# Latent stream: products of x times the gain, with the norm's factor applied as they leave PSUM

### What does this kernel compute?

```python
def half_ffn(x, shift, scale, gate, g, w_gate, w_up, w_down):
    h = rmsnorm(x, g) * (1 + scale) + shift
    return x + 0.5 * gate * swiglu(h, w_gate, w_up, w_down)      # swiglu: (silu(h@w_gate) * (h@w_up)) @ w_down

for layer in range(2):
    x_l = half_ffn(x_l, ...)
    h_l = rmsnorm(x_l, norm_g[layer, 1]) * (1 + mod_l[:, 4]) + mod_l[:, 3]
    y_l = fourier_na_mixer(h_l, ...) if layer == 0 else mla_mixer(h_l, ...)
    x_l = x_l + mod_l[:, 5] * y_l
    x_l = half_ffn(x_l, ...)
return rmsnorm(x_l, final_g)
```

### What was edited?

`rsqrt(mean(x*x)) * (x*gain) @ W + shift @ W` takes the place of `(rsqrt(mean(x*x)) * x * gain + shift) @ W`: the factor belongs to a token, which is a column of the product. The operand is `x*gain` (256 columns) with the shift as two more columns (`SX = S + 2`), split into high (`act_lat_high`) and low (`dve_lat_low`), as soon as a tile's residual is done. DVE multiplies each product by the factor as it leaves PSUM (`tg`, `tu`; `rsx` holds ones in the two columns), and the shift's column is added as a bias or scalar of the next operation. The sum of the last square stands behind the second unit's high parts. The operand has two sets of buffers. In the stage of the neighbourhood attention the values come as tiles of channels (`abt`, in place of the four `abv` units) and are turned by TensorE; the order of weight units is queries, values, keys. The four first weight units are split at the end of the expert stage, and several tiles lie at other addresses.

```diff
+SX = S + 2
+                    if L == DEPTH - 1 and Q >= QUADS - 2:
+                        for s in range(2):
+                            act_high(act, 2 * (Q - QUADS + 2) + s)
...
+        def act_lat_high(act, n, k):
+            L, j = NORMS[n]
+            if k == 0:
+                act.activation(high[n][:, :, S:SX], mods[:, L, 3 * j * KD:(3 * j + 1) * KD, :], ACT.Copy).then_inc(l_sh, 1)
+            if n:
+                act.wait_ge(l_res, 8 * (n - 1) + k + 1)
+            act.activation(high[n][:, k, 0:S], hT[:, k, :], ACT.Copy, scale=gA[:, L, j, k, LAT:LAT + 1]).then_inc(l_h, 1)
+        def dve_lat_low(dve, n, k):
...
+            dve.scalar_tensor_tensor(out=low[n][:, k, 0:S], in0=hT[:, k, :], scalar=gA[:, L, j, k, LAT:LAT + 1],
+                                     in1=high[n][:, k, 0:S], op0=ALU.mult, op1=ALU.subtract).then_inc(l_l, 1)
-        def act_lat_h(act, n):
-        def dve_lat_apply(dve, n):
...
+        def pe_first_units(pe, n, units):
+            pe.wait_ge(l_sh, n + 1)
+            for i, (u, out) in enumerate(units):
+                pe.wait_ge(w_low, u + 1)
+                for k in range(KD):
+                    cols = slice(k * P, (k + 1) * P)
+                    pe.wait_ge(l_h, 8 * n + k + 1)
+                    pe.matmul(out, wr[:, u % SPLIT, cols], high[n][:, k, :], start=(k == 0), stop=False)
+                    pe.matmul(out, wl[:, u % SPLIT, cols], high[n][:, k, :], start=False, stop=False)
+                if n == 0 and i >= 2:
+                    for k in range(4 * (i - 2), 4 * (i - 1)):
+                        pe_lat_stat(pe, n, k)
+                if n and i == 1:
+                    pe_lat_stat(pe, n, 7)
...
             for m in range(KF):                       # DVE in an FFN
+                dve.wait_ge(sp_used, s0 + 2 * m + 1)
...
+                dve.tensor_tensor(tg[:, m % 2, :], bank[m % 2][:, 0:SX], rsx[:, :], ALU.mult).then_inc(l_tg, 1)
+                if m:
+                    f_product(m - 1)
                 dve_low(dve, s0 + 2 * m + 4)
+                if m:
+                    f_low(m - 1)
                 dve.wait_ge(sp_used, s0 + 2 * m + 2)
...
-                dve.tensor_tensor(ft[:, m % 2, :], sg[:, m % 2, :], bank[2 + m % 2][:, 0:S], ALU.mult).then_inc(l_f, 1)
+                dve.tensor_tensor(tu[:, m % 2, :], bank[2 + m % 2][:, 0:SX], rsx[:, :], ALU.mult).then_inc(l_tu, 1)
                 dve_low(dve, s0 + 2 * m + 5)
...
             for d in range(23):                       # DVE in the down products
+                ready = [m for m in range(KD) if last_unit(m) + 1 == d]
+                for m in ready:
+                    dve_residual(dve, n, m)
                 if d < (18 if F == 3 else 22):
                     dve_low(dve, s0 + 48 + d)
-                for m in range(KD):
-                    if last_unit(m) + 1 == d:
-                        dve_residual(dve, n, m)
+                if F < 3:
+                    for m in ready:
+                        dve_lat_low(dve, n + 1, m)
...
+            for t in range(4, 16):                    # TensorE, neighbourhood attention
+                pe.wait_ge(ab_t, t - 3)
+                pe_normed_unit(pe, 1, LAB_U + t, bank[t % 4][:, 0:SX])
+            pe.wait_ge(ab_ev, 12 + 12)
+            for b in range(NB):
+                for c in range(4):
+                    last = pe.transpose(bank[4 + b][:, c * P:(c + 1) * P], lab_vT[:, c, b * P:(b + 1) * P], ident[:])
+                last.then_inc(ab_vt, 1)
```

More of the change, by code:

```diff
@@ L188, in program @@
         block1 = ExitStack()
+        qkT = sb(block1, "qkT", [P, 24, S])
+        xc = sb(block1, "xc", [P, KD, S])
         x = sb(block1, "x", [P, NB, D])
@@ L1449, in vector @@
                         dve_norm_scale(dve, z + 2, [0])
+                    if L == DEPTH - 1 and Q >= QUADS - 2:
+                        for s in range(2):
+                            dve_low(dve, 2 * (Q - QUADS + 2) + s)
                     if Q == QUADS - 1:
@@ L1489, in act_lat_square @@
             act.activation(sqb[:, k % 4, :], hT[:, k, :], ACT.Square).then_inc(l_sq, 1)
+        def act_lat_high(act, n, k):
[6 more added lines that the diff above has]
+        def dve_lat_low(dve, n, k):
+            L, j = NORMS[n]
+            if k == 0:
+                dve.wait_ge(l_sh, n + 1)
+                dve.tensor_tensor(low[n][:, :, S:SX], mods[:, L, 3 * j * KD:(3 * j + 1) * KD, :], high[n][:, :, S:SX],
+                                  ALU.subtract).then_inc(l_shl, 1)
+            dve.wait_ge(l_h, 8 * n + k + 1)
+            if n:
+                dve.wait_ge(l_res, 8 * (n - 1) + k + 1)
+            dve.scalar_tensor_tensor(out=low[n][:, k, 0:S], in0=hT[:, k, :], scalar=gA[:, L, j, k, LAT:LAT + 1],
+                                     in1=high[n][:, k, 0:S], op0=ALU.mult, op1=ALU.subtract).then_inc(l_l, 1)
         def act_lat_root(act, n):
@@ L1493, in act_lat_root @@
             act.activation(rs[:, 3, :], bank[6][:, 0:S], ACT.Sqrt, bias=half[:, 2:3]).then_inc(l_root, 1)
-        def act_lat_h(act, n):
[L1496 to L1501, removed]
         def dve_lat_rstd(dve, n):
             dve.wait_ge(l_root, n + 1)
-            dve.reciprocal(rs[:, 0, :], rs[:, 3, :]).then_inc(l_rs, 1)
+            dve.reciprocal(rsx[:, 0:S], rs[:, 3, :]).then_inc(l_rs, 1)
             dve.wait_ge(l_rs, n + 1)
-        def dve_lat_apply(dve, n):
[L1510 to L1519, removed]
         def dve_residual(dve, R, m):
@@ L1559, in pe_units_three, with pe_normed_unit, pe_unit_three @@
                     pe.wait_ge(l_h, 8 * n + k + 1)
-                    pe.matmul(out, wr[:, u % SPLIT, cols], hr[:, k, :], start=(k == 0), stop=False)
-                    pe.matmul(out, wl[:, u % SPLIT, cols], hr[:, k, :], start=False, stop=False)
-            for u, out, _, _ in units:
+                    pe.matmul(out, wr[:, u % SPLIT, cols], high[n][:, k, :], start=(k == 0), stop=False)
[5 more added lines that the diff above has]
+                    pe_lat_stat(pe, n, 7)
+            pe.wait_ge(l_shl, n + 1)
+            for u, out in units:
                 for k in range(KD):
                     pe.wait_ge(l_l, 8 * n + k + 1)
-                    last = pe.matmul(out, wr[:, u % SPLIT, k * P:(k + 1) * P], hl[:, k, :], start=False, stop=(k == KD - 1))
+                    last = pe.matmul(out, wr[:, u % SPLIT, k * P:(k + 1) * P], low[n][:, k, :], start=False, stop=(k == KD - 1))
                 last.then_inc(sp_used, 1)
-        def pe_unit_three(pe, u, out, high, low):
+        def pe_normed_unit(pe, n, u, out):
+            pe_unit_three(pe, u, out, [high[n][:, k, :] for k in range(KD)], [low[n][:, k, :] for k in range(KD)])
+        def pe_unit_three(pe, u, out, a_high, a_low):
             pe.wait_ge(w_low, u + 1)
             for k in range(KD):
-                last = pe_three(pe, out, u, k, high[k], low[k], k == 0, k == KD - 1)
+                last = pe_three(pe, out, u, k, a_high[k], a_low[k], k == 0, k == KD - 1)
             last.then_inc(sp_used, 1)
@@ L1575, in pe_ffn @@
             n, s0 = FFN_NORM[F], S0[F]
-            pe_units_three(pe, n, [(s0 + t, bank[2 * (t % 2) + t // 2][:, 0:S], None, 0) for t in range(4)])
+            pe_first_units(pe, n, [(s0 + t, bank[2 * (t % 2) + t // 2][:, 0:SX]) for t in range(4)])
             for t in range(4, 44):
                 m = t // 2
-                pe.wait_ge(l_f if t % 2 else l_si, KF * F + m - 1)
-                pe_unit_three(pe, s0 + t, bank[2 * (t % 2) + m % 2][:, 0:S], [hr[:, k, :] for k in range(KD)],
-                              [hl[:, k, :] for k in range(KD)])
+                pe.wait_ge(l_tu if t % 2 else l_tg, KF * F + m - 1)
+                pe_normed_unit(pe, n, s0 + t, bank[2 * (t % 2) + m % 2][:, 0:SX])
             for d in range(22):
@@ L1594, in pe_ffn, with f_high @@
                         pe_lat_stat(pe, n + 1, m)
-            for m in range(KD):
-                if last_unit(m) + 2 > 21:
-                    pe_lat_stat(pe, n + 1, m)
+            if F == 3:
+                pe_lat_stat(pe, 6, 7)
         def act_ffn(act, F):
             n, s0 = FFN_NORM[F], S0[F]
[L1601 to L1604, removed]
+            def f_high(m):
+                act.wait_ge(l_f, KF * F + m + 1)
+                act.activation(fr[:, m, :], ft[:, m % 2, :], ACT.Copy).then_inc(l_fr, 1)
+            act_lat_root(act, n)
             for m in range(KF):
-                act.wait_ge(sp_used, s0 + 2 * m + 1)
+                act_high(act, s0 + 2 * m + 4)
+                act.wait_ge(l_tg, KF * F + m + 1)
                 if m >= 2:
                     act.wait_ge(l_f, KF * F + m - 1)
-                act.activation(sg[:, m % 2, :], bank[m % 2][:, 0:S], ACT.Silu).then_inc(l_si, 1)
-                act_high(act, s0 + 2 * m + 4)
+                act.activation(sg[:, m % 2, :], tg[:, m % 2, 0:S], ACT.Silu, bias=tg[:, m % 2, S:S + 1]).then_inc(l_si, 1)
+                if m:
+                    f_high(m - 1)
```

(166 more changed lines are left out.)

39 lines of the change are left out of this document (19 added, 20 removed).

### Where does the old version spend its time?

How to read it: one execution, slowest core, us unless ns; L and a number is a source line. 1 busy time by engine, 2 the same in 40 slices (tenths; PEclk the granted TensorE clock), 3 DMA queues, 4 the chain that set the end, 5 groups by cost and what they waited for, 6 DMA issues and landing times. The chain is left out here.

```text
span 3415.5 us, 42952 instructions
## 1 busy us (share of the span) xinstructions
PE 3038.6 (89%) x15684; PEld 2411.6 (71%) x15684; DVE 2343.4 (69%) x4681; ACT 993.0 (29%) x1993; POOL 1279.7 (37%) x1177
## 2 busy tenths in 40 slices
PE   7998899887777899879989799959999999989998
PEld 5876556655544587657667576729987998986898
DVE  7786988876656777799897766676544555545554
ACT  2312322210231231231211100034445444435443
POOL 1113777777667211267766776650000000000000
PEclk9999999999999899989999899979999999999999
DMA  9677999999999866799999999985561554542352
GB/s 381 221 245 271 378 409 404 408 409 407 379 343 385 323 229 230 261 371 409 408 394 409 387 409 409 409 313 180 182 202 56 162 183 150 188 145 93 110 187 93
DMA packets 271841, 984.60 MB, mean 288 GB/s; under 512 B 31424, under 2 KB 33216, under 8 KB 271376
## 3 DMA queue, kind: packets, MB, share of 16 engines
q0 software_dynamic: 168512, 616.97, 46.6%
q1 hardware_dynamic: 102256, 361.75, 30.4%
q10 hardware_dynamic: 864, 3.15, 0.3%
HBM read 980.69 MB, written 1.05 MB: 287 GB/s over the span
## 5 line engine op out<-in xcount | busy, mean ns | idle before, releaser
L263 PE MATMUL bank<-hT,ring 128*128 128x256 f32 x3872 | 883.7, 387 | 24.2 <-ACT hT L842 15.4
L263 PEld LDWEIGHTS bank<-hT,ring 128*128 128x128 f32 x3872 | 749.4, 195 | 166.7 <-issue 36.4
L387 POOL DMA_INDIRECT gring<-in_expert_v,idx x512 | 609.0, 1189 | 271.2 <-issue 152.8
L387 POOL DMA_INDIRECT gring<-in_expert_u,idx x512 | 591.4, 1155 | 287.3 <-issue 148.6
L506 PE MATMUL bank<-gring,dg 128*128 128x512 f32 x1008 | 525.1, 666 | 162.7 <-DMA gring<-in_expert_v,idx 150.6
L1542 DVE TENSOR_TENSOR wl<-ring,wr 128x1024 fp32r<-128x1024 f32 x309 | 378.0, 1225 | 418.2 <-ACT wr L1537 418.2
L1247 DVE CUSTOM_DVE_ANT_0 gring<-gring,t_tok 128x1024 f32<-128x1024 f32 x512 | 603.8, 1224 | 45.9 <-DMA gring<-in_expert_u,idx 35.6
L1218 DVE SCALAR_TENSOR_TENSOR x<-gring,wts,x 128x1024 f32<-128x1024 f32 x260 | 334.0, 1285 | 244.4 <-DMA gring<-in_expert_v,idx 182.3
L506 PEld LDWEIGHTS bank<-gring,dg 128*128 128x128 f32 x1008 | 206.7, 213 | 417.7 <-issue 378.8
L1546 PE MATMUL bank<-hr,wr 128*128 128x256 f32 x1448 | 407.9, 282 | 0.9 <-DVE hl L1936 0.7
L1547 PE MATMUL bank<-hl,wr 128*128 128x256 f32 x1448 | 404.4, 279 | 0.0
(11 more groups left out here) (319 smaller groups left out, 3880.2 us busy)
## 6 DMA issues: line engine op xcount, KB each, us to landing
ring<-in_stream SPq DMA_DIRECT2D x679, 512.0 KB
t_tok<-in_ada POOLq DMA_DIRECT2D x72, 512.0 KB, 5.7
gring<-in_ada POOLq DMA_DIRECT2D x72, 512.0 KB, 5.6
gring<-in_expert_u,idx POOLq DMA_INDIRECT x512
gring<-in_expert_v,idx POOLq DMA_INDIRECT x512
na_bias_sb<-in_na_bias POOLq DMA_DIRECT2D x1, 4096.0 KB, 17.0
x<-in_x SPq DMA_DIRECT2D x2, 512.0 KB, 7.6
gs<-in_cond ACTq DMA_DIRECT2D x2, 512.0 KB, 4.8
```

The lines of the kernel that those rows point to most:

```text
L263: last = pe.matmul(out, w[:, k * P:(k + 1) * P], act_T[:, k, :], start=(k == 0), stop=(k == KD - 1))
L387: pool.indirect_dma_start(out=gring[:, N % GR, :], out_offset=None, in_=table, in_offset=bass.IndirectOffsetOnAxis(ap=idx[:, b, 4 * (Q % 3 ...
```

### What were the times without the change?

| | |
|---|---|
| median of 3 runs | 3403.47 us (3400.01 to 3403.59) |
| the profiled execution's own time | 3417.33 us |
| its span in the trace | 3415.5 us |
| TensorE matmul busy (share of span) | 3038.6 us (89%) |
| TensorE weight load busy | 2411.6 us (71%) |
| VectorE (DVE) busy | 2343.4 us (69%) |
| ScalarE (ACT) busy | 993.0 us (29%) |
| matmuls of the stage from 2320 to 2500 us | TensorE busy 177.07 of 180 us, granted clock 1.00 of full speed |
| around the second norm, 2500 to 2560 us | TensorE busy 53.66 of 60 us, granted clock 0.91 |
| first matmul on a normalised tile | at 2311.3 us |
| one multiply by gain and factor, 128x256 (line 1514) | 0.48 us on DVE |
| the reciprocal of a norm, 128x256 (line 1505) | 1.75 us on DVE |

### What was predicted before the run?

The prediction took TensorE to set the pace in the latent stream, losing time at the norms. Its terms, 46 + 8 - 5 - 8, gave about 40 us gained: 3364 us, between 3350 and 3384.

### What happened to the run time?

Change in run time: -1.1%.

The changed kernel takes 3367.44 us (median of 4 runs, 3363.67 to 3369.94) against 3403.53 us (4 runs, 3400.01 to 3409.77): a ratio of 0.9891, 95% interval 0.9874 to 0.9908, about 36 us less.

The account below looks back on a forecast made before the run.

Parts of the forecast that it names:

- The change takes the factor off that path: Latent stream's norms: sums, root and reciprocal run beside the first four units, removing most of 50.7 us of TensorE waits.
- 3 to 6 us stay: Latent stream: of the 50.7 us of waits, this much remains at the final norm and in small waits inside stages.
- what still stands ahead of the last residual: After each FFN: a rounding copy of 1.06 us and a subtraction of 1.23 us; 5 us added back.
- 8 to 11 us of waits: Latent stream: 3 to 6 us at the final norm and inside stages, plus 5 us added back after the FFNs.
- The stop it worked out at an FFN's end: After each FFN: 3.3 us until the last residual and new product are done, against 1.65 us of first-unit products meanwhile.
- The slow spacing: After norm stops: some 22 products 0.21 us apart instead of 0.12, about 2 us a norm; some 8 us come back.
- The price of 258 columns: About 4,700 products widened from 256 columns: 0.9 ns each by columns, 4 us in all.
- What the transposes and the longer evacuations cost: Ahead of the attention: transposes for the values and a longer evacuation cost 2 us.
- The strongest way to slower: 258-wide products with unaligned rows cost a tenth more: 4,700 times 12 ns, 56 us, ending near 3418 us; slower overall 0.07.

### Why was the prediction right, and where its reasons were not?

The main cause, as measured: TensorE hardly stops any more in the latent stream (waits for squares and operands of 10.6 us instead of 50.7), and two parts of the change did this, in about equal shares. One is the overlap, by which the first four units run on x times the gain while the sum, root and reciprocal are made. With the wait for the reciprocal put back in front of them the kernel took 3407.0 us, and nothing of the gain was left. The other is the order, by which residual and square come ahead of the split of the next weights. Alone, on the kernel before, it gave 18 of the 36 us (3386.3 us); taken out of the changed kernel it cost 18 us (a ratio to before of 0.9945 instead of 0.9891), so that the overlap by itself keeps the other 18. The traces of the latent stream alone put the order at 21 and 25 of 40 us.

- **The time.** Forecast were 3364 us and about 40 us gained; the kernel took 3367.4 us, 36 us less. From the last root ahead of the latent stream on, the traces differ by 40.3 us, of which some 4 us may belong to the long execution that was profiled of the kernel before.
- **The step that failed: "The change takes the factor off that path".** The prediction put nearly all of the 50.7 us of waits for squares and normalised tiles down to that. Of the 25.9 us for squares, 16.3 us went with the order alone, with the factor still on the path. Most of them, 13 us, were not waits between stages but 27 of about 0.5 us inside the down products, where a square stood behind a rounding of 1.06 us and a residual behind a subtraction of 1.23 us; the prediction let 3 to 6 us stay for such small waits and the final norm together. Another 4.6 us were at the two norms behind the output products. The diff moved these lines; the prediction spoke of them only as what still stands ahead of the last residual. The change contains both, so the waits' total came out all the same; as far as the reason given goes, that was luck.
- **What stays.** It let 8 to 11 us of waits stay; the changed kernel waits 10.6 us for squares and operands. The stop it worked out at an FFN's end, 3.3 us against 1.65 us of products, was seen at the second norm as 1.28 us.
- **The slow spacing.** Some 8 us were to come back, and about 9 did. In the trace of before, 139 products of the latent stream follow each other some 0.21 us apart at a granted clock of 0.50, which costs 13 us; in that of the changed kernel 45 do, which costs 4 us. Behind the five later norms of the changed kernel the granted clock is 1.00 throughout; with the reciprocal waited for it is 0.50 again at each. At the first norm, ahead of which TensorE still idles, it starts at 0.50 after the change too.
- **The price of 258 columns.** Forecast were 4 us, by the number of columns, 0.9 ns a product. The two columns cost 1.2 ns: without them the kernel was 7 us faster, 5 to 6 us of it by this. A second part stood in no term: with 256 columns the same products still ran 1.1 ns slower than before, and the down products, which the change does not widen, 0.9 ns slower. In all, the up products of the four FFNs take 9.2 us longer than before (460.1 instead of 450.9 us) and the down products about 2 us. This is the term that was mis-sized: about 11 us instead of 4.
- **The sum as the traces have it.** Waits 40 us less, slow spacing 9 us less, products 11 us more: 38 us, against 40.3 us. What the transposes and the longer evacuations cost is within what this leaves open. In the trace, the stretch from one norm's first low parts to the next's fell by 9 to 10 us over an FFN, but by 4.3 us over the neighbourhood attention and 3.4 us over the MLA. The first norm gave nothing that lasted: its first low parts come 3.0 us sooner after the last root, and the slower products of that FFN take nearly all of it back (2.7 us), so that its down products start 174.6 us behind that root, before 174.3 us.
- **The strongest way to slower** was a product a tenth dearer for its width, 12 ns. It was dearer by 2.3 ns in all (2.8 ns in the first FFN). By the prediction's own sum, 56 us in place of 4 would have ended at 3416 us rather than 3418.

That the change carries a price shows in the kernel with the wait put back. It has the new order, which alone gives 18 us, and still ends where the kernel before does, 21 us behind the one with the order alone (3407.0 against 3386.3 us). Of these, some 13 us are the pace: about 7,400 closely packed products at a mean of 0.1192 instead of 0.1175 us. Another 5 us are waits (39.5 against 34.8 us), since a square now follows the rounding of the next operand. The overlap has to earn this back first, and then gives its 18 us.

### What carries over to other kernels?

A factor that belongs to a row or column of the result can be applied as the product leaves its accumulator; then the sum it needs runs beside the first products, and only the slower pace of the products and the work at the exit are paid. Before giving a restructured path the credit, look at which lines merely changed places: here, moving a half-microsecond operation that TensorE waits for ahead of a one-microsecond one that nobody needs yet was worth as much as the algebra. Here the two gains added, since one removed stops between stages and the other mostly stops inside them; the way to know is to undo each alone.

### What did the runs show of the hardware that was not expected?

A stop of 1.28 us in the stream of products left the granted clock at 1.00, 2.4 GHz, in the changed kernel. Where the reciprocal was waited for, with two matmuls in 4 us, it fell to 0.50, 1.2 GHz, and 15 products took 3.30 us. The Trainium skill, "TensorE: Matmul & The Clock Gate", section "What's actually happening", names these two states, 4/8 and 8/8 of the pulses; the traces agree, with products 0.21 and 0.12 us apart. So a stop costs more than its length, or not, by whether the clock falls with it: of the 40 us that the wait put back cost, 29 us are waits (39.5 - 10.6), and about 10 us are slow products (151 at half clock instead of 45).

Two columns more in 256 cost 1.2 ns a product, somewhat more than their share by number of 0.9 ns (0.1201 against 0.1189 us a step in three of the four FFNs, 0.1206 in the first). And the same 256 columns ran 1.1 ns slower in the changed kernel than before (0.1189 against 0.1178 us); so did, by 0.9 ns, down products whose operands have the width and the rows of before (0.1186 against 0.1178 us). The reason for neither is shown here.
